# Norms, panel order and output-weight splits of a spatial gating layer, re-staged around its input projection

**Profiler page.** The page is one execution under the profiler, slowest core; times in us unless marked ns, Lnnn a source line. Parts: engine busy times, 40 slices in busy tenths (PEclk is TensorE's granted clock), DMA queues, the critical chain, the costliest instruction groups (busy, mean ns, idle before and its releaser), DMA issues.

```text
span 2579.6 us, 28968 instructions
## 1 busy us (share of the span) xinstructions
PE 2389.9 (93%) x10524; PEld 1794.9 (70%) x10524; DVE 1595.9 (62%) x1406; ACT 1312.5 (51%) x1333; POOL 300.7 (12%) x210
## 2 busy tenths in 40 slices
PE   6999899989959999999989899979499999999897
PEld 3344366667648888888857687767288888888666
DVE  4041255552378888888956523343598888888664
ACT  2100033332247787787853333312287787877643
POOL 0000000000002122222113000000112221221130
PEclk9999999989969999999999899989799999999999
DMA  3100000200449999999961232201599999999721
GB/s 149 49 25 12 0 8 7 79 1 1 160 162 380 385 383 386 387 389 383 382 240 49 106 114 66 66 11 69 185 367 384 389 383 386 386 382 384 269 103 74
DMA packets 142115, 524.93 MB, mean 203 GB/s; under 512 B 18368, under 2 KB 19648, under 8 KB 137696
## 3 DMA queue, kind: packets, MB, share of 16 engines
q1 hardware_dynamic: 123616, 490.42, 50.2%
q0 software_dynamic: 18432, 33.60, 3.4%
HBM read 511.36 MB, written 46.14 MB: 216 GB/s over the span
## 4 chain that ended last, share of the span: by engine, by line
PE 89%; DVE 6%; ACT 2%; issue 1%; DMA 1%; SPq 0%; DVEq 0%; ACTq 0%; POOLq 0%
PE banks L1406 14%; PE banks L1407 14%; PE banks L1408 14%; PE banks L603 10%; PE banks L1964 7%; PE banks L447 5%; PE banks L449 5%; PE banks L448 5%; PE banks L578 3%; PE banks L838 2%; PE banks L1385 2%; PE banks L1730 2%; PE banks L873 2%; PE banks L858 1%; PE banks L1429 1%
## 5 line engine op out<-in xcount | busy, mean ns | idle before, releaser
L1372 DVE TENSOR_TENSOR m__lo<-ring,m__hi 128x2048 fp32r<-128x2048 f32 x384 | 863.1, 2287 | 134.4 <-ACT m__hi L1369 134.2
L1369 ACT ACTIVATE m__hi<-ring 128x2048 fp32r<-128x2048 f32 x384 | 721.0, 1911 | 123.4 <-PE banks L1408 84.0
L1406 PE MATMUL banks<-m__hi,m__xh 128*128 128x512 f32 x1024 | 406.6, 397 | 5.0 <-DVE m__xl L1501 4.7
L1408 PE MATMUL banks<-m__hi,m__xl 128*128 128x512 f32 x1024 | 400.9, 392 | 0.0
L1407 PE MATMUL banks<-m__lo,m__xh 128*128 128x512 f32 x1024 | 400.6, 391 | 0.0
L603 PE MATMUL banks<-mix_xt,ring 128*128 128x512 f32 (+1 forms) x576 | 248.7, 593 | 1.6 <-ACT mix_xt L306 0.8
L1406 PEld LDWEIGHTS banks<-m__hi,m__xh 128*128 128x128 f32 x1024 | 193.7, 189 | 45.4 <-DVE m__xl L1501 5.5
L1408 PEld LDWEIGHTS banks<-m__hi,m__xl 128*128 128x128 f32 x1024 | 193.2, 189 | 40.7
L1407 PEld LDWEIGHTS banks<-m__lo,m__xh 128*128 128x128 f32 x1024 | 193.6, 189 | 38.4
L1406 PE MATMUL banks<-m__hi,m__hh 128*128 128x512 f32 x512 | 201.7, 394 | 10.7 <-DVE m__hl L1508 10.7
L603 PEld LDWEIGHTS banks<-mix_xt,ring 128*128 128x128 f32 (+1 forms) x576 | 106.4, 186 | 143.2 <-issue 142.1
(11 more groups left out here) (285 smaller groups left out, 3702.6 us busy)
## 6 DMA issues: line engine op xcount, KB each, us to landing
ring<-w_gate SPq DMA_DIRECT2D x128, 1024.0 KB, 9.6
ring<-w_up SPq DMA_DIRECT2D x128, 1024.0 KB, 11.2
ring<-w_down SPq DMA_DIRECT2D x128, 1024.0 KB, 9.8
p_rows<-y_dram SPq DMA_DIRECT2D x16, 1024.0 KB, 5.5
ring<-w_in_o SPq DMA_DIRECT2D x16, 1024.0 KB, 5.1
xn_dram<-m_r_xn SPq DMA_DIRECT2D x16, 512.0 KB, 2.6
ring<-w_ple_gate SPq DMA_DIRECT2D x8, 1024.0 KB, 6.6
ring<-w_in_e SPq DMA_DIRECT2D x10, 768.0 KB, 5.8
```

The lines of the kernel that those rows point to most:

```text
L1369: eng.activation(self.hi[:, slot, :], src, ACT.Copy).then_inc(self.s_hi.sem, 1)
L1372: eng.tensor_tensor(self.lo[:, slot, :], src, self.hi[:, slot, :].bitcast(F32), ALU.subtract)\
L1406: pe.matmul(o, xhk, wh_, start=st, stop=False)
L1408: ins = pe.matmul(o, xlk, wh_, start=False, stop=en)
```

**Old kernel.**

| what | before |
|---|---|
| measured, median of three | 2580.36 us |
| the profiled execution's own time | 2581.33 us |
| its span | 2579.6 us |
| TensorE busy over the span | 2389.9 us (93%) |
| mean granted TensorE clock | 0.965 |
| embedding product, 1360.0 to 1455.6 us: VectorE busy | 49.81 us of 95.6 |
| the same stretch: ScalarE busy | 35.23 us |
| a rounded copy of a weight unit, 128x2048, ScalarE | 1.91 us |
| the remainder of a weight unit, 128x2048, VectorE | 2.29 us |
| gelu of 128x512 from a v panel, and its square with read-out | 0.59 us, 0.60 + 0.19 us |
| eight transposes of one token tile, inside the embedding product | 0.87 us |
| TensorE's waits for the gelu copies of a u panel | 2.3 us in 2 waits, longest 1.9 |

**Reference program.**

```python
def spatial_gating_mixer(hn, w_in, v_norm, w_s, b_s, w_out):     # hn = rms_norm(h, norm_mix[1])
    z = gelu(hn @ w_in)                                          # 1024 x 1024 @ 1024 x 2048
    u, v = z[..., :1024], z[..., 1024:]
    v = rms_norm(v, v_norm).reshape(1, 8, 128, 8, 128)           # chunks of 128 tokens, 8 channel groups
    s = einsum('gts,bcsgd->bctgd', tril(w_s), v) + b_s.T[:, :, None]
    return (u * s.reshape(1, 1024, 1024)) @ w_out

# ahead of it, in the first layer
h = h + sigmoid(rms_norm(h, norm_ple[0]) @ w_gate) * (p[0] @ w_proj)
```

**Patch.** The gating norm's squares, reciprocal roots, scalings, transposes and splits of tiles 0 to 3 are placed inside the last tiles of the embedding product, tile by tile, and the roots of both norms are made by GpSimd (`pow`). PSUM banks are released to a panel group by group. In the second half the v panels come ahead of the u panels; gates 8 to 11 run ahead of unit 13 and gates 12 to 15 ahead of unit 14, with their results kept in `sv` until the u panels arrive. Output weight units 0, 1 and 2 and the first two input tiles are split during units 13 to 15, unit 3 after unit 15. Buffers have other places in the arena for it. Blank lines, and lines that only rename or place, are left out.

```diff
-    def pe(self, pe, t):
+    def pe(self, pe, t, between=None):
         pe.wait_ge(*self.s_xl(t + 1))
         for c in range(2):
+            if c and between:
+                between()
...
-    def pe(self, pe):
+    def pe(self, pe, nxt=None):
-            self.g.pe(pe, t)
+            self.g.pe(pe, t, (lambda: nxt.transposes(pe, 3)) if nxt and t == NT - 1 else None)
             if t + 2 < NT:
                 self.transposes(pe, t + 2)
+            if nxt and t in (5, 6):
+                for j in ((0,), (1, 2))[t - 5]:
+                    nxt.transposes(pe, j)
...
+    PANELS = (0, 1, 2, 3, 2, 3, 0, 1)
+    SETS = (4, 0, 4, 0, 0, 0, 0, 0)
+    SLOT = (0, 1, 2, 0, 1, 2, 0, 3)
+    GATES = {10: range(0, 4), 12: range(4, 8), 13: range(8, 12), 14: range(12, 16)}
...
+        self.v0 = a("v0", [P, 4, SG])
-        self.v = a("v", [P, NT, SG])
-        self.hi = a("hi", [P, 2, UNIT], F32R)
+        self.v1 = a("v1", [P, 4, SG])
+        hi1 = a("hi1", [P, UNIT], F32R)
+        self.hi = [a.go(112)("hi0", [P, UNIT], F32R)[:], hi1[:]]
+        self.sv = a.go(16)("sv", [P, 4, 512])
...
+        for hf in range(2):
+            pool.wait_ge(*self.s_ev(24 if hf else 16))
+            for t in range(4 * hf, 4 * hf + 4):
+                n, one = t, rstd[:, t:t + 1]
+                pool.tensor_tensor(one, self.ssv[:, 0, t:t + 1], self.ssv[:, 1, t:t + 1], ALU.add)\
+                    .then_inc(self.s_vm.sem, 1)
+                pool.wait_ge(*self.s_vm(2 * n + 1))
+                pool.tensor_tensor(one, one, eps_c, ALU.add).then_inc(self.s_vm.sem, 1)
+                pool.wait_ge(*self.s_vm(2 * n + 2))
+                pool.tensor_tensor(one, one, cols[:, C_MHALF:C_MHALF + 1], ALU.pow).then_inc(self.s_vr.sem, 1)
...
+    def transposes(self, pe, t):
+        pe.wait_ge(*self.s_xn(t + 1))
+        if t < 2:
+            pe.wait_ge(*self.ple.g.s_xl(NT - 1 + t))
+        elif t in (4, 5):
+            pe.wait_ge(*self.s_ev(12))
+        else:
+            pe.wait_ge(*self.s_xl(t - 1))
...
+    def free(self, panel, j):
+        if panel == 0:
+            return (self.ple.s_sg(15), self.ple.s_sg(16), self.ple.s_sg(16), self.s_sq(2 * NT))[j]
+        if panel == 1:
+            return self.s_xl(4)
+        if panel in (2, 3):
+            return self.s_ev(4 * panel - 8 + j + 1)
+        return self.s_ev(4 * panel - 4 + j + 1)
     def unit(self, pe, n):
         panel, second = divmod(n, 2)
-        free = {0: self.norm.s_ss(2 * NT), 1: self.s_xl(4), 2: self.s_ev(4), 3: self.s_ev(8), 4: self.s_ev(16),
-                5: self.s_ev(20), 6: self.s_ev(24), 7: self.s_t(SGG)}[panel]
-        if not second:
-            pe.wait_ge(*free)
         pe.wait_ge(*self.s_wl(n + 1))
         for j in range(4):
+            if not second:
+                pe.wait_ge(*self.free(panel, j))
...
     def gate(self, pe, m):
         hf, g = divmod(m, SGG)
-        if m % 8 == 0:
+        if m == 0:
             pe.wait_ge(*self.s_mask(1))
+            pe.wait_ge(*self.s_xl(NT))
+        if g == 0:
             pe.wait_ge(*self.s_vs(4 * hf + 4))
-            pe.wait_ge(*(self.s_ev(32) if hf else self.s_xl(NT)))
-        if 4 <= m < 8:
+        if m >= 4:
             pe.wait_ge(*self.s_t(m - 3))
...
     def pe(self, pe):
-        for t in range(4):
-            self.norm.transposes(pe, t)
         pe.wait_ge(*self.s_xl(4))
         for n in range(16):
             if n == 8:
-                pe.wait_ge(*self.s_ev(12))
                 for t in range(4, NT):
-                    self.norm.transposes(pe, t)
+                    self.transposes(pe, t)
                 pe.wait_ge(*self.s_xl(NT))
-            if n in (10, 12):
-                for m in range(2 * n - 20, 2 * n - 16):
-                    self.gate(pe, m)
+            for m in self.GATES.get(n, ()):
+                self.gate(pe, m)
             self.unit(pe, n)
         pe.wait_ge(*self.used(15))
         pe.nop().then_inc(unit_pe, 1)
-        for m in range(SGG, 2 * SGG):
-            self.gate(pe, m)
...
+    def early_act(self, act, t):
+        if t >= 1:
+            self.square(act, t - 1)
+        if t == 5:
+            self.x_hi(act, 0)
+            self.w_hi(act, 0)
+        if t == 6:
+            self.x_hi(act, 1)
+            self.x_hi(act, 2)
+        if t == NT - 1:
+            self.square(act, NT - 1)
     def act(self, act):
-        self.w_hi(act, 0)
-        self.norm.out_act(act, 2)
-        self.norm.out_act(act, 3)
         self.w_hi(act, 1)
         for n in range(1, 16):
             if n == 8:
-                self.panel_out(act, 3)
-                for t in range(4, NT):
-                    self.norm.out_act(act, t)
+                self.x_hi(act, 4)
+                self.x_hi(act, 5)
+                self.panel_out(act, 3, (0,))
+                self.x_hi(act, 6)
+                self.panel_out(act, 3, (1,))
+                self.x_hi(act, 7)
+                self.panel_out(act, 3, (2, 3))
             if n + 1 < 16:
                 self.w_hi(act, n + 1)
             if n % 2 == 0 and n != 8:
                 self.panel_out(act, n // 2 - 1)
-            if n == 8:
-                self.root(act, 0)
-            if n >= 14:
+            if n == 13:
                 act.wait_ge(*self.s_s(SGG))
-                out1.g.w_hi(act, n - 14)
+                out1.g.w_hi(act, 0)
+            if n == 14:
+                act.wait_ge(*self.s_s(2 * SGG))
+                out1.g.w_hi(act, 1)
+                act.wait_ge(*self.s_y(SGG))
+                for t in range(2):
+                    out1.g.x_hi(act, t, out1.x(t))
+            if n == 15:
+                act.wait_ge(*self.used(14))
+                out1.g.w_hi(act, 2)
         self.panel_out(act, 7)
-        self.root(act, 1)
-        for n in range(2, 4):
-            out1.g.w_hi(act, n)
         act.wait_ge(*self.s_y(16))
-        for t in range(2):
-            out1.g.x_hi(act, t, out1.x(t))
+        out1.g.w_hi(act, 3)
...
     def v_norm(self, dve, hf):
-        four = slice(4 * hf, 4 * hf + 4)
-        dve.wait_ge(*self.s_ev(16 * hf + 16))
-        dve_chain.link(dve, dve.tensor_tensor(rstd[:, four], self.ssv[:, 0, four], self.ssv[:, 1, four], ALU.add))
-        dve.tensor_scalar(rstd[:, four], rstd[:, four], 1.0 / SG, EPS, ALU.mult, ALU.add)\
-           .then_inc(self.s_mean.sem, 1)
-        dve.wait_ge(*self.s_root(hf + 1))
-        dve_chain.link(dve, dve.reciprocal(rstd[:, four], rstd[:, four]))
         for t in range(4 * hf, 4 * hf + 4):
-            dve.tensor_scalar(self.v[:, t, :], self.v[:, t, :], rstd[:, t:t + 1], None, ALU.mult)\
+            dve.wait_ge(*self.s_vr(t + 1))
+            dve.tensor_scalar(self.v(t), self.v(t), rstd[:, t:t + 1], None, ALU.mult)\
                .then_inc(self.s_vs.sem, 1)
-    def y(self, dve, m):
-        hf, g = divmod(m, SGG)
-        uts = self.ut[:, g, hf * 512:(hf + 1) * 512]
-        if m:
-            dve.wait_ge(*self.s_y(m))
+    def bias(self, dve, m, out):
+        g = m % SGG
         dve.wait_ge(*self.s_s(m + 1))
-        dve.scalar_tensor_tensor(self.tmp[:].rearrange("p (t c) -> p t c", c=P),
-                                 bank(self.s_bank(m)).rearrange("p (t c) -> p t c", c=P),
+        dve.scalar_tensor_tensor(out.rearrange("p (t c) -> p t c", c=P),
+                                 bank(4 + m % 4).rearrange("p (t c) -> p t c", c=P),
                                  cols[:, C_VN + g:C_VN + g + 1],
                                  self.bs[:, g, :].unsqueeze(1).to_broadcast([P, 4, P]),
                                  ALU.mult, ALU.add).then_inc(self.s_t.sem, 1)
+    def multiply(self, dve, m, s):
+        hf, g = divmod(m, SGG)
+        uts = self.ut[:, g, hf * 512:(hf + 1) * 512]
         dve.wait_ge(*self.s_t(m + 1))
-        dve.tensor_tensor(uts, uts, self.tmp[:], ALU.mult).then_inc(self.s_y.sem, 1)
+        dve.tensor_tensor(uts, uts, s, ALU.mult).then_inc(self.s_y.sem, 1)
+    def early_dve(self, dve, t):
+        if t == 4:
+            dve.wait_ge(*self.s_g(16))
+            self.scale(dve, 0)
+            self.scale(dve, 1)
+        if t == 5:
+            self.scale(dve, 2)
+            self.x_lo(dve, 0)
+            self.scale(dve, 3)
+            self.w_lo(dve, 0)
+        if t == 6:
+            self.x_lo(dve, 1)
+            self.scale(dve, 4)
+            self.x_lo(dve, 2)
+            self.scale(dve, 5)
     def dve(self, dve):
-        self.w_lo(dve, 0)
-        for t in (2, 3):
-            self.norm.scale(dve, t + 3)
-            self.norm.out_dve(dve, t)
-        self.norm.scale(dve, 7)
         self.w_lo(dve, 1)
+        self.scale(dve, 6)
+        self.scale(dve, 7)
         for n in range(1, 16):
             if n == 8:
                 for t in range(4, NT):
-                    self.norm.out_dve(dve, t)
+                    self.x_lo(dve, t)
             if n + 1 < 16:
                 self.w_lo(dve, n + 1)
             if n == 8:
                 self.v_norm(dve, 0)
                 dve.wait_ge(*self.s_bs(16))
```

(179 more changed lines are left out.)

16 lines of the change are left out of this document (6 added, 10 removed).

**Outcome.** The kernel now needs 1.4% less time.

The changed kernel takes 2542.43 us, the median of four runs (2541.89 to 2543.47), against 2580.06 us (2578.51 to 2581.18) before: a ratio of 0.9855, 95% interval 0.9838 to 0.9872, or 37.6 us less. The profiled execution's span fell from 2579.6 to 2541.3 us, its mean granted clock rose from 0.965 to 0.971.

A forecast was written before the change was run, and what follows sets the result against it. The prediction took the stage to be bound by TensorE, which stops in three places. Its terms, 13 + 0.3 + 19.4 + 1.3 + 2.3 - 6, gave 30 us less: 2550 us, range 2543 to 2558.

The forecast's parts named there:

- About 13 us go: Before the first gating unit: of the 16.6 us TensorE hole about 13 us go, the 32 transposes remain.
- Nearly the same 9 us: Between the two halves of the gating units: the TensorE hole of 9.3 us stays nearly the same, 9 us.
- 19.4 us go: After the last unit: of the 26.9 us TensorE hole 19.4 us go, the gates' two times 3.75 us remain.
- 2.3 us of waits for gelu copies: In the gating stage: group-wise bank release removes most of the 2.3 us wait for the gelu copies.
- 1.3 us of half-clock matmuls behind the gap: Behind the hole after the last unit: about 1.3 us of matmuls at half clock go too.
- I charge 5 us, plus 1 us at half clock: Second half: the GpSimd v norm, 12 us for four tiles, adds a wait after unit 12, 5 us plus 1 us.
- a nearly unbroken run of matmuls losing its clock: Slower case in the gating units: at half clock four units would cost 45 us, giving 2595 us; chance of slower 0.02.

The follow-up runs named there:

- the first part alone put back: Changed kernel with transposes, rounded copies and remainders of token tiles 0 to 3 and the split of weight unit 0 behind the embedding product again: 2556.51 us.
- the second alone put back: Changed kernel, second-half panels u, u, v, v; gates 8 to 15, v norm and splits of output units 2, 3 and input tiles after unit 15: 2565.41 us.

**Why the time lies below the forecast range.**

The main cause of the gain is the removal of two holes of TensorE. The hole of 16.6 us between the embedding product and the first gating unit shrank to 0.3 us, and the one of 26.9 us between the last unit and the output product to 0.3 us. With the first part alone put back the kernel took 2556.5 us, 14.1 more than changed; with the second alone put back 2565.4 us, 23.0 more. That is 37.1 of the 37.6 us. The time lies below the range because the forecast charged 6 us for a wait that didn't come.

Point by point:

- "About 13 us go" before unit 0, the first unit of gating weights: 16.30 us of hole less 3.50 us of transposes that moved into the embedding product, 12.8 us. Right. The forecast didn't count the lower clock behind this hole: units 0 to 7 took 90.97 us before and 89.63 after, 1.3 us more gain.
- "Nearly the same 9 us" between the halves: 9.37 before, 8.92 after. Right.
- "19.4 us go" behind unit 15, the last, and 2.3 us of waits for gelu copies with them: the stretch from unit 8 to the output product shrank by 21.09 us (128.11 to 107.02). The sum of the two terms, 21.7 us, is close; units 8 and 9, behind the middle hole, lost 1.0 us against before (25.22 us for 24.21), with 14 matmuls at the lower clock for eight. The 19.4 us are partly luck. They leave two times 3.75 us for the eight gates, from a row of 16 matmuls that was read as four gates. A gate has eight matmuls (the eight gates' 64 took 9.09 us in all), so that row is two gates at the lower clock. In the changed kernel the gates run at the upper clock, where four take 3.57 us.
- "1.3 us of half-clock matmuls behind the gap": the first seven output matmuls ran at the lower level before, 0.43 us each, and at the upper level after; the stretch from there to the first expert's rows is 1.77 us shorter. Right in size.
- "I charge 5 us, plus 1 us at half clock" for the v norm on GpSimd, whose scaled v tiles gates 8 to 15 read: this is the step that failed. The forecast took 12 us for four tiles, three operations of 2.97 us together per tile, from the embedding stage's mean, and so saw the last v tile scaled 20 us after unit 11, where gates 4 to 7 and unit 12 cover 15. The chain started when forecast (7.0 us after unit 11, forecast 7.4), but ran 6.4 us, from 1615.32 to 1621.73. The last v tile was scaled at 1622.5, 14.2 us after unit 11 and some 0.6 us ahead of the end of unit 12 at 1623.10, so TensorE never waited. With the charge taken out, the forecast's own sum is 36 us, 2544 us, inside its range. The 1.3 us at the lower clock in units 0 to 7, which it left out, make up the rest; the changed trace was also 0.8 us ahead before the stage began, unexplained and within the scatter of runs.

Why the mean misled is seen in the timelines. In the embedding product of the kernel before, the small GpSimd operations of five of the eight tiles all end with, or 0.4 us behind, a VectorE instruction. Here are two of them, and then VectorE's instructions beside them (start, us, engine, line, names):

```profile
1376.96 1.12 POOL L1815 TENSOR_TENSOR rstd<-rstd,cols 128x1 f32<-128x1 f32 x1
1378.15 1.60 POOL L1817 TENSOR_TENSOR rstd<-rstd,cols 128x1 f32<-128x1 f32 x1
```

```profile
1375.56 1.28 DVE L1825 SCALAR_TENSOR_TENSOR p_xn<-h,rstd,gain 128x1024 f32<-128x1024 f32 x1
1376.75 2.60 DVE L1671 SCALAR_TENSOR_TENSOR h<-p_rows,w_tok,h 128x1024 f32<-128x1024 f32 x2
```

VectorE's two combines of 1.30 us each end near 1378.05 and 1379.35. The epsilon step ends at 1378.08, and the power step, which needs 0.55 us when nothing holds it, at 1379.75. In the changed kernel's second v norm VectorE's instructions are shorter, those of L2163 read PSUM, and there are gaps between the last scalings. GpSimd first:

```profile
1615.32 0.23 POOL L1954 TENSOR_TENSOR rstd<-mix_ssv 128x1 f32<-128x1 f32 x1 [49.70 <-ACT banks L2105]
1615.63 0.19 POOL L1957 TENSOR_TENSOR rstd<-rstd,cols 128x1 f32<-128x1 f32 x1
1615.90 0.55 POOL L1959 TENSOR_TENSOR rstd<-rstd,cols 128x1 f32<-128x1 f32 x1
1616.41 0.65 POOL L1954 TENSOR_TENSOR rstd<-mix_ssv 128x1 f32<-128x1 f32 x1
1617.14 0.19 POOL L1957 TENSOR_TENSOR rstd<-rstd,cols 128x1 f32<-128x1 f32 x1
...
1618.66 0.58 POOL L1957 TENSOR_TENSOR rstd<-rstd,cols 128x1 f32<-128x1 f32 x1
1619.32 0.94 POOL L1959 TENSOR_TENSOR rstd<-rstd,cols 128x1 f32<-128x1 f32 x1
```

```profile
1615.54 0.75 DVE L2163 SCALAR_TENSOR_TENSOR mix_tmp<-banks,cols,gain 128x512 f32<-128x512 f32 x1
1616.32 0.69 DVE L2174 TENSOR_TENSOR mix_ut<-mix_ut,mix_tmp 128x512 f32<-128x512 f32 x1
1617.05 0.75 DVE L2163 SCALAR_TENSOR_TENSOR mix_tmp<-banks,cols,gain 128x512 f32<-128x512 f32 x1
...
1618.45 1.41 DVE L2156 TENSOR_SCALAR mix_v<-mix_v,rstd 128x1024 f32<-128x1024 f32 x2
```

The operation at 1616.41 is held: it ends at 1617.06, just behind the product of two SBUF tensors that VectorE had begun at 1616.32. Under the instruction that reads PSUM, the one at 1617.14 takes 0.19 us. Those at 1618.66 and 1619.32 are held by the two scalings, which read only one tensor, in SBUF: they end at 1619.24 and 1620.26, and the scalings near 1619.20 and 1619.86.

Two kernels, run once each, test the part of the inputs at equal VectorE load: with eight more products of 128x512 on VectorE around the chain, the chain took 7.2 us if both inputs came from SBUF, and 4.6 us if one came from PSUM. No run tests the scalings alone. The Trainium skill, page "SBUF — State Buffer", section "SBUF: two separate sides", says that VectorE and GpSimd share a port pair which one instruction holds to its end, VectorE's among them when it runs in a two-port mode, or when it has two SBUF inputs and GpSimd reads SBUF. GpSimd's durations agree: 7.2 us of chain against 4.6. For VectorE no wait is seen: its product of 128x512 stayed at 0.69 to 0.71 us.

That the charge was wrong in length and not in kind is shown by running the chain twice: 11.0 us of chain made TensorE wait 4.0 us, made the four gates behind it take 5.46 instead of 3.57 us, and cost 7.0 us in all. The 4.6 us of additional chain, less the 0.6 us of slack, are the 4.0 us of wait.

The way in which it could have ended slower, a nearly unbroken run of matmuls losing its clock, did not come: units 0 to 7 were granted 1.00 over 89.6 us, where they had 0.98 before. Its price of 45 us for four units was also too high: 48 matmuls of 0.43 us are 20.6 us a unit, so some 37 us.

**What to carry to other kernels.**

Price a small GpSimd chain by what VectorE runs beside it at its new place, not by the mean of its old place: take the uncontended duration of each operation, and add the rest of the VectorE instruction under way wherever that reads two SBUF tensors or scales one of 128x1024 in SBUF. This is slightly too long: for the epsilon step at 1376.96 above it gives 1.28 us, and it took 1.12. A hole of TensorE in front of a unit costs its length plus the matmuls at the lower clock behind it, so both go when work is moved ahead of it. When a step moves under a matmul unit, compute the slack of the last value to arrive: here it was 0.6 us, and a chain longer by one tile, 1.6 us, would have held TensorE for about 1 us (an estimate from these two numbers).

**What the runs showed of the hardware.**

The same 128x1 addition on GpSimd took 0.19 us alone and up to 1.98 us when it began under a VectorE subtraction of 128x2048 with two SBUF inputs (2.29 us), and the power step 0.55 to 1.60 us. VectorE's product of 128x512 stayed at 0.69 to 0.71 us throughout.

A scaling of 128x1024 on VectorE with a single SBUF tensor (0.75 us) held GpSimd as well: the addition under it took 0.58 us. Under VectorE instructions of 128x512 that read PSUM it stayed at 0.19 us.

The number of matmuls at 0.43 us behind a wait of TensorE differed from kernel to kernel. In the kernel before, TensorE ran the eight gates inside the hole of 26.9 us and then waited 11.9 us, and seven output matmuls took 0.43 us (granted clock 0.53 over these 3.3 us). With the second part put back it waited 12.0 us behind the same gates, and 14 did (0.52 over 6.3 us). With the splits put late it waited 5.8 us behind an unbroken run of units, and again 14 did (0.52 over 6.2 us). The length of the wait didn't tell it.
